# One shared on-chip region for successive tiles, and loads moved into the preceding stage, in an eight-core encoder layer

**Trace summary.** The page is one execution under the profiler, slowest core; times in us unless marked ns, Lnnn a source line. Parts: engine busy times, 40 slices in busy tenths (PEclk is TensorE's granted clock), DMA queues, the critical chain, the costliest instruction groups (busy, mean ns, idle before and its releaser), DMA issues. The chain is left out here.

```text
span 1466.1 us, 22912 instructions; the slowest of 8 cores (1451.9 to 1466.1 us)
## 1 busy us (share of the span) xinstructions
PE 1133.3 (77%) x6768; PEld 536.0 (37%) x6768; DVE 791.1 (54%) x1406; ACT 684.9 (47%) x1157; POOL 450.6 (31%) x570
## 2 busy tenths in 40 slices
PE   0449977942557799889429999999971689999996
PEld 0224433411324444334204444445430234444443
DVE  1887868311653488785102333323330468888875
ACT  1414333401424411885115666666655356666654
POOL 6122312218977511110202323333303012222221
PEclk9979988975889999999759999999995799999998
DMA  9555785679992355455375857786518944544431
GB/s 161 74 72 79 135 154 87 123 145 132 161 176 49 72 120 115 102 121 143 124 114 96 188 106 185 131 171 130 112 36 215 232 128 148 153 161 149 139 116 72
DMA packets 186939, 187.93 MB, mean 128 GB/s; under 512 B 74537, under 2 KB 166569, under 8 KB 184770
## 3 DMA queue, kind: packets, MB, share of 16 engines
q1 hardware_dynamic: 145202, 145.94, 41.3%
q0 software_dynamic: 41616, 40.52, 20.0%
HBM read 165.33 MB, written 60.51 MB: 154 GB/s over the span
## 5 line engine op out<-in xcount | busy, mean ns | idle before, releaser
L1173 ACT ACTIVATE sb_PT<-ps 128x512 bf16<-128x512 f32 (+3 forms) x256 | 138.1, 541 | 133.2 <-PE ps L1242 127.8
L358 PE MATMUL ps<-sb_xt,sb_wu 128*128 128x512 bf16 x768 | 172.3, 384 | 24.2 <-DVE sb_wu L406 20.9
L801 PE MATMUL ps<-sb_xn,sb_wq 128*128 128x512 bf16 (+1 forms) x800 | 179.2, 380 | 8.4 <-DVE sb_sg L930 4.4
L614 POOL TENSOR_TENSOR sb_MMr<-sb_II,sb_sc 128x896 bf16<-128x896 bf16 x64 | 109.2, 1708 | 236.4 <-PE ps L1284 236.4
L261 POOL DMA_DIRECT2D sb_xt<-xT x128 | 68.2, 600 | 187.2 <-PE ps L358 184.3
L1583 PE MATMUL ps<-sb_wgate,sb_h1T 128*128 128x512 bf16 x512 | 119.2, 387 | 7.2 <-DMA sb_wgate<-w_gate 5.9
L1235 PE MATMUL ps<-sb_BT,sb_KT 64*128 64x384 bf16 (+5 forms) x288 | 97.7, 343 | 34.3 <-DMA sb_tab<-g_d 33.8
L1583 PE MATMUL ps<-sb_wout,sb_msT 128*128 128x512 bf16 x512 | 118.7, 386 | 5.0 <-DMA sb_wout<-w_out 3.2
L358 PEld LDWEIGHTS ps<-sb_xt,sb_wu 128*128 128x128 bf16 x768 | 75.8, 99 | 119.7 <-issue 32.9
L614 POOL TENSOR_TENSOR sb_MM<-sb_II,sb_sc 128x896 bf16<-128x896 bf16 x64 | 108.6, 1761 | 24.2 <-PE ps L837 24.2
L801 PEld LDWEIGHTS ps<-sb_xn,sb_wq 128*128 128x128 bf16 x800 | 76.3, 99 | 101.8 <-issue 21.2
(11 more groups left out here) (170 smaller groups left out, 2138.3 us busy)
## 6 DMA issues: line engine op xcount, KB each, us to landing
sb_xt<-xT POOLq DMA_DIRECT2D x128, 128.0 KB, 7.2
sb_xr<-x_own SPq DMA_DIRECT2D x32, 512.0 KB, 5.2
out<-sb_et SPq DMA_DIRECT2D x32, 512.0 KB, 2.7
sb_TZ<-kk_d SPq DMA_DIRECT2D x128, 120.0 KB, 4.4
u_d<-sb_ut SPq DMA_DIRECT2D x16, 512.0 KB, 8.6
sb_U<-u_d SPq DMA_DIRECT2D x64, 128.0 KB, 11.9
sb_xn<-xTn POOLq DMA_DIRECT2D x64, 128.0 KB, 5.9
v_d<-sb_sv SPq DMA_DIRECT2D x34, 192.0 KB, 2.0
```

The source lines that it names most:

```text
L358: ins = q.matmul(B.f32(k), lhsT=wu[:, kt, c0 + ct * 128:c0 + (ct + 1) * 128], rhs=x[:, kt, :], start=(kt == 0), stop=(kt == 7))
L614: return q.tensor_tensor(out=MM[:].rearrange("p k (w c) -> p k w c", w=2), in0=II[:].rearrange("p (w c) -> p w c", w=2).unsqueeze(1).broad ...
L801: ins = q.matmul(B.f32(f)[:, 0:w], lhsT=wq[:, kt, w0 + i * 128:w0 + (i + 1) * 128], rhs=x[:, kt, 0:w], start=(kt == 0), stop=(kt == 7))
L1173: B.emptied(k, q.activation(out=PT[f % 8][0:F.K, 0:F.n], in_=B.f32(k)[0:F.K, 0:F.n], func=AF.Exp))
```

**Starting point.**

- time, median of 3 runs: 1466.71 us (1465.64 to 1467.66)
- time of the profiled execution: 1467.77 us
- its span on the slowest core (cores: 1451.9 to 1466.1): 1466.1 us
- TensorE matmuls busy: 1133.3 us, 77% of the span
- VectorE, ScalarE, GpSimd busy: 791.1, 684.9, 450.6 us
- granted TensorE clock, mean of the slowest core: 0.911

**Reference program.**

```python
def reference(...):
    hn = rms_norm(h, norm_pre)
    u_s, z_s, q, k, v, z_n = jnp.split(hn @ w_in, splits, axis=-1)
    y_s = gelu(s5_bidirectional(u_s, ...))            # linear recurrence in both directions, 32 groups
    y_s = y_s * sigmoid(y_s @ w_glu + b_glu) * silu(z_s)
    y_n = neighborhood_attention_2d(q, k, v, rpb) * silu(z_n)   # 8 heads, 8 x 16 window, position bias
    h = h + rms_norm(concat([y_s, y_n]) @ w_out, norm_post)
    e = rms_norm(p @ w_ple, ple_norm)
    return h + sigmoid(h @ w_ple_gate) * e
```

**Modification.** A region `R` of 22 KB per partition and the table `BT` now live through all four stages. `R` holds, in turn, the parameters of the first stage, tiles of the second (half of U, the z tiles, the bias rows), K and V of the even pairs of heads, and two of the four parts of y; a third part of y goes into the first half of `BT`. With that, three groups of loads are issued earlier. V of the first pair is loaded by the second stage's SyncE program after the store of the second tile of the last q block, and K and Q of the first pair ahead of the last z_n store. Three of the four parts of y are loaded by the third stage at its group 28 of 32, and the fourth at the start of the tail. The bias tables of the two heads of a pair have a semaphore each, so a head's scores wait for its own tables alone. Also, the second quarter of U is issued only once the first has landed, y is stored three groups earlier (the last part apart), and ScalarE waits for `b_glu` after the GELU. The diff, without the renaming of tiles and of arguments:

```diff
-        par = sbt(nc, st, "par", [128, 2, 2144], F32)
+        par = R[:, 0:8576].bitcast(F32).rearrange("p (d c) -> p d c", d=2)
...
-        m1 = sbt(nc, st, "m1", [128, 8, 144], F32)
+        m1 = R[:, 8576:10880].bitcast(F32).rearrange("p (g c) -> p g c", g=8)
         m2 = sbt(nc, st, "m2", [128, 8, 144], F32)
-        yi, yf = [m[:].rearrange("p a b -> p (a b)")[:, 0:NK * 32].rearrange("p (k g) -> p k g", g=32) for m in (m1, m2)]
+        yi, yf = [m.rearrange("p a b -> p (a b)")[:, 0:NK * 32].rearrange("p (k g) -> p k g", g=32) for m in (m1, m2[:])]
...
-def phase_states(c, U, BT, sc, AA, AB, identM, II, ST):
+def load_values(q, d, dr, V, p, strips=range(4)):
+    V = V.rearrange("p (t e) -> p t e", e=192)
+    vs = dr["v_d"].rearrange("t p e -> (t p) e").rearrange("(r a k) e -> k r a e", a=4, k=16)
+    for a in strips:
+        for kr in range(8):
+            nb = 9 if kr < 4 else 8
+            d.start(q.dma_start(out=V[kr * 16:kr * 16 + 16, a:4 * (nb - 1) + a + 1:4, :],
+                                in_=vs[:, kr:8 * (nb - 1) + kr + 1:8, a, 192 * p:192 * p + 192]))
+def phase_states(c, R, U, BT, sc, AA, AB, identM, II, ST, first):
     nc, dr, B = c.nc, c.dr, c.banks
     with ExitStack() as st:
-        U1 = [sbt(nc, st, "U1_%d" % i, [128, 8, 512], BF16) for i in range(2)]
+        U1 = [sbt(nc, st, "U1_0", [128, 8, 512], BF16)[:], R[:, 0:4096].rearrange("p (g c) -> p g c", g=8)]
         MM = [sbt(nc, st, "MM%d" % i, [128, 7, 128], BF16) for i in range(4)]
-        zb = [sbt(nc, st, "zb%d" % i, [128, 512], BF16) for i in range(4)]
+        zb = [R[:, 8704 + 512 * i:9216 + 512 * i] for i in range(4)]
...
-        gt = sbt(nc, st, "gt", [128, 4, 34 * 32], BF16)
+        gt = R[:, 4352:8704].rearrange("p (a c) -> p a c", a=4)
...
             load_u(e, q, 0)
+            d_U[0].wait(e, 15)
             load_u(e, q, 1)
...
                     d_gt.wait(e, 0)
-                    d_g.start(q.dma_start(out=dr["g_d"], in_=gt[:]))
+                    d_g.start(q.dma_start(out=dr["g_d"], in_=gt))
                 for f in fills_at(g):
                     store(e, q, f)
             for i, f in enumerate(late):
                 store(e, q, f)
+                if f == ("q", 7, 1):
+                    B.wait_full(e, ("Z", 95))
+                    for x in fills:
+                        if x[0] == "v":
+                            d_sv[nv[x] % 3].wait(e, nv[x] // 3)
+                    load_values(q, first["v"], dr, R[:, 4352:11264], 0)
+                if f == ("zn", 7, 2):
+                    for x in fills:
+                        if x[0] in ("k", "q") and x[2] == 0:
+                            d_sg[ng[x] % 8].wait(e, ng[x] // 8)
+                    first["kq"].start(q.dma_start(out=R[:, 0:4352], in_=dr["k_d"][0]))
+                    first["kq"].start(q.dma_start(out=BT[:, 0:32, :].rearrange("p a b -> p (a b)"), in_=dr["q_d"][0]))
                 if i == 86:
...
+def gated_part(R, BT, ct):
+    x = (R[:, 0:4096], BT[:, 0:32, :].rearrange("p a b -> p (a b)"), R[:, 4352:8448])[ct]
+    return x.rearrange("p (j c) -> p j c", j=8)
 class Fill:
...
-        KT = many("KT", 2, [128, 4352], BF16)
+        KT = [R[:, 0:4352], sbt(nc, st, "KT1", [128, 4352], BF16)[:]]
         QT = [BT[:, 32 * i:32 * i + 32, :].rearrange("p a b -> p (a b)") for i in range(2)]
-        V = many("V", 2, [128, 36, 192], BF16)
+        Vf = [R[:, 4352:11264], sbt(nc, st, "V1", [128, 36 * 192], BF16)[:]]
+        V = [x.rearrange("p (t e) -> p t e", e=192) for x in Vf]
...
-        d_TZ, d_kq, d_v, d_tab = [[c.loads("%s%d" % (n, i)) for i in range(2)] for n in ("TZ", "kq", "va", "tab")]
+        d_TZ = [c.loads("TZ%d" % i) for i in range(2)]
+        d_kq, d_v = [[first[n], c.loads(n + "1")] for n in ("kq", "v")]
+        d_tab = [c.loads("tab%d" % i) for i in range(4)]
         d_zn, d_mixT = [[c.loads("%s%d" % (n, i)) for i in range(4)] for n in ("zn", "mixT")]
         d_y = c.loads("y")
         s_mm, s_zero, s_pv, s_rec, s_wt = [c.sem("n_" + n) for n in ("mm", "zero", "pv", "rec", "wt")]
         ydv = dr["y_d"].rearrange("(g h) j c -> j h g c", h=16)
         gdv = dr["g_d"]
-        vdv = dr["v_d"].rearrange("t p e -> (t p) e")
         fills = score_fills()
         NF = len(fills)
         LAG = 3
-        N_TAB = 2 * (8 + 4 + 8)
+        N_TAB = 8 + 4 + 8
...
             e = c.sp.on(q)
-            load_kq(e, q, 0)
             for h in range(2):
                 load_tab(e, q, 0, h)
             load_tz(e, q, 0)
-            for a in range(4):
-                load_v(e, q, 0, a)
             load_tz(e, q, 1)
...
                     load_v(e, q, p, g % 8 - 4)
-                if g % 8 == 4 and g >= 8:
+                if g % 8 == 1 and g >= 8:
                     store_y(e, q, g // 8 - 1)
+                if g == 28:
+                    B.wait_full(e, ("s", 191))
+                    wait_values(e, 191)
+                    d_y.wait(e, 23)
+                    for ct in range(3):
+                        d_yg[ct].start(q.dma_start(out=gated_part(R, BT, ct), in_=dr["y_d"][ct * 128:(ct + 1) * 128]))
                 if g % 2 == 1 and g // 2 + 2 < 16:
...
                 B.wait_full(e, ("s", 64 * (p - 1) - 1))
-            d_kq[p % 2].start(q.dma_start(out=KT[p % 2][:], in_=dr["k_d"][p]))
+            d_kq[p % 2].start(q.dma_start(out=KT[p % 2], in_=dr["k_d"][p]))
             d_kq[p % 2].start(q.dma_start(out=QT[p % 2], in_=dr["q_d"][p]))
         def load_v(e, q, p, a):
             if p >= 2:
                 wait_values(e, 64 * (p - 1) - 1)
-            vs = vdv.rearrange("(r a k) e -> k r a e", a=4, k=16)
-            for kr in range(8):
-                nb = 9 if kr < 4 else 8
-                d_v[p % 2].start(q.dma_start(out=V[p % 2][kr * 16:kr * 16 + 16, a:4 * (nb - 1) + a + 1:4, :],
-                                             in_=vs[:, kr:8 * (nb - 1) + kr + 1:8, a, 192 * p:192 * p + 192]))
+            load_values(q, d_v[p % 2], dr, Vf[p % 2], p, (a,))
...
             e.wait_ge(s_zero, 5)
-            d = d_tab[p % 2]
             i = 2 * (p % 2) + h
+            d = d_tab[i]
             src = gdv[16 * (2 * p + h):16 * (2 * p + h) + 16]
...
-            e.wait_ge(d_tab[F.p % 2].sem, 16 * N_TAB * (F.p // 2 + 1))
+            e.wait_ge(d_tab[2 * (F.p % 2) + F.e].sem, 16 * N_TAB * (F.p // 2 + 1))
...
-        ygT = sbt(nc, st, "ygT", [128, 4, 8, 512], BF16)
+        ygT = [gated_part(R, BT, ct) for ct in range(3)] + [sbt(nc, st, "ygT3", [128, 8, 512], BF16)[:]]
...
-        d_yg = [c.loads("ygT%d" % i) for i in range(4)]
...
-            ysrc = dr["y_d"].rearrange("(ct p) j c -> p ct j c", p=128)
+            d_yg[3].start(q.dma_start(out=ygT[3], in_=dr["y_d"][384:512]))
             d_bglu.start(q.dma_start(out=bglu[:], in_=dr["b_glu"]))
-            for ct in range(4):
-                d_yg[ct].start(q.dma_start(out=ygT[:, ct, :, :], in_=ysrc[:, ct, :, :]))
...
             e = c.act.on(q)
-            d_bglu.wait(e, 0)
             for ct in range(4):
                 d_yg[ct].wait(e, 0)
-                q.activation(out=ygT[:, ct, :, :], in_=ygT[:, ct, :, :], func=AF.Gelu_apprx_tanh).then_inc(s_yg, 1)
+                q.activation(out=ygT[ct], in_=ygT[ct], func=AF.Gelu_apprx_tanh).then_inc(s_yg, 1)
+            d_bglu.wait(e, 0)
             for n in range(AHEAD):
...
+        R = sbt(nc, st0, "R", [128, 11264], BF16)
+        BT = sbt(nc, st0, "BT", [128, 64, 128], BF16)
+        first = {n: c.loads(n + "0") for n in ("kq", "v")}
+        d_yg = [c.loads("ygT%d" % i) for i in range(4)]
         with ExitStack() as st:
             CfS = sbt(nc, st, "CfS", [128, 64, 144], BF16)
             sc = sbt(nc, st, "sc", [128, 2, 7, 64], F32)
             II = sbt(nc, st, "II", [128, 128], BF16)
-            BT = sbt(nc, st, "BT", [128, 64, 128], BF16)
             AA = sbt(nc, st, "AA", [128, 2, 32], F32)
             AB = sbt(nc, st, "AB", [128, 2, 32], F32)
-            phase_a(c, BT, CfS, sc, AA, AB, identM, II)
+            phase_a(c, R, BT, CfS, sc, AA, AB, identM, II)
             U = sbt(nc, st, "U", [128, 32, 512], BF16)
             ST = sbt(nc, st, "ST", [128, 2, 32, 64], BF16)
-            phase_states(c, U, BT, sc, AA, AB, identM, II, ST)
-            phase_attend(c, U, CfS, sc, identM, II, ST, BT)
-        phase_tail(c, identM)
+            phase_states(c, R, U, BT, sc, AA, AB, identM, II, ST, first)
+            phase_attend(c, R, U, CfS, sc, identM, II, ST, BT, first, d_yg)
+        phase_tail(c, identM, R, BT, d_yg)
     return nc
```

More of the change, by code:

```diff
@@ L141, in ssm_power, with phase_a @@
     return row[i]
-def phase_a(c, BT, CfS, sc, AA, AB, identM, II):
+def phase_a(c, R, BT, CfS, sc, AA, AB, identM, II):
     nc, dr, B = c.nc, c.dr, c.banks
@@ L548, in sp_prog @@
             e = c.sp.on(q)
-            d_par.start(q.dma_start(out=par[:], in_=dr["ssm_par"].rearrange("d p c -> p d c")))
+            d_par.start(q.dma_start(out=par, in_=dr["ssm_par"].rearrange("d p c -> p d c")))
```

(16 more changed lines are left out.)

**After the run.** The kernel now needs 0.68% less time.

With the change the kernel takes 1459.06 us (median of 16 runs) where the kernel before, beside it, takes 1468.28 us; the ratio is 0.9932, with an interval of 0.9913 to 0.995. Three or four of the 16 runs of either kernel fell into a slower state of the chip; the medians hold them, the ratio compares the others alone. The kernel is some 10 us faster. The profiled execution took 1457.66 us, with spans of 1437.5 to 1455.8 us on its cores.

What follows compares the result with a forecast made beforehand. The change acts at three stage starts, where TensorE idles behind loads, while steady stretches keep their work. Tail -10, start of attention -4 and first U -1 sum to -15 us: 1452 us, range 1443 to 1463.

Steps and rivals of the forecast that it cites:

- Tail: Start of the tail: loads bind it, DMA saturated at 227 GB/s; three parts of y leave it, -10 us.
- two bounds: Tail: GELUs and first gate matmul begin 6 to 8 us sooner; 3.1 MB less at 227 GB/s, at most 14 us.
- Loading the parts at group 28 of attention: Group 28 of attention: the moved loads meet DMA engines with busy digits 5 and 1 and should cost nothing.
- Start of attention: V's 13.56 us wait vanishes, but the second stage closes 13 us later and toeplitz tables bind; net -4 us.
- First U: Wait for U: 2.1 MB at 110 GB/s is 19 us; holding back the second quarter gives about -1 us.

**Why the prediction was right in its direction and range, and where its sum was off.**

It forecast 1452 us, 15 us faster, as the sum of three stage starts; measured were 1459.06 us, a ratio of 0.9932, or about 10 us faster. The main cause of the gain is that three of the four parts of y, 3.1 MB, are no longer loaded at the start of the tail, where the DMA engines are saturated (227 GB/s between 1129 and 1158 us of the kernel before) and TensorE waits for weights: from the start of the tail to the end the median core takes 347.6 us instead of 359.6. The other two terms did not come: the start of attention was forecast to gain 4 us and costs 2.5, and the wait for U gains 0.2 us where 1 was forecast. The sum is off by 5 us and not more because the tail gave 2 us above its forecast.

**Tail, forecast -10 us: right, with -12 us.** The -10 us was picked between two bounds, 6 to 8 us from GELUs that need not wait for y and 14 us from 3.1 MB at 227 GB/s; no step said where between them, so that it came near is in part luck. From the start of the tail to its first `w_gate` matmul the median core took 74.0 us before and 63.5 after. With all of y loaded in the tail again, and all else changed, the kernel took 1.0018 of before, so the rest of the change has no net gain. A run that loads the same 3.1 MB once more at the start of the tail, into tiles that nobody reads, tells the two bounds apart: its GELUs began with the stage, but the stretch was 73.2 us again and the time 1.0013 of before. It is the bytes. The wait that they lengthen is the one for `w_gate`, the last weight of the tail's start: its last load landed 73.8 us after the start of the tail before, 62.5 us after the change and 73.0 us with the dead loads (medians of the cores), and TensorE waited for it 3.1 to 8.4 us on all eight cores before, and on one core (3.7 us) after. In the kernel before the granted clock was at the lower of its two levels, 1.2 GHz, from 1178.6 to 1185.4 us, around that wait, and the first 16 matmuls on `w_gate` took 6.13 us; after the change they took 3.62 us at 2.4 GHz. Most of what the tail gains behind that point (some 1.6 us) is likely this; no run shows it alone.

The reverse, the bytes gone and the GELUs as late as before, was not run. With the change the slowest core still waits 6.41 us for `w_out` and 5.90 us for p behind its first gate matmul (`w_glu`), more than the 7.4 us by which that matmul comes sooner (23.1 and 15.7 us after the start of the tail), so little of the gain should hang on the GELUs (an estimate from these rows). The DMA views of the tail's start (KB each, median us from issue to landing) show the same for `w_gate`: before,

```profile
sb_wgate<-w_gate POOLq DMA_DIRECT2D x8, 256.0 KB, 54.8
```

after,

```profile
sb_wgate<-w_gate POOLq DMA_DIRECT2D x8, 256.0 KB, 45.3
```

and with the dead loads

```profile
sb_wgate<-w_gate POOLq DMA_DIRECT2D x8, 256.0 KB, 51.7
```

The weights come by GpSimd's queue, y and the dead loads by SyncE's; here loads on the one held back the landings on the other. By the Trainium skill (DMA: Bandwidth & Descriptors, section "Issuing engines are not separate DMA queues") transfers started by different engines run on the same 16 DMA engines and interleave; the three landing times agree.

**Loading the parts at group 28 of attention, forecast as free: right.** From 1050 to 1090 us, the stretch in which they load, TensorE is busy 37.69 of 40 us on the slowest core of both traces, while the core's traffic goes from 77 to 131 GB/s. The windows view, before and after (us, busy of PE, PEld, DVE, ACT and POOL, clock, DMA share, GB/s):

```profile
1050.00:1090.00 40.00, 37.69 (x283) 19.15 (x282) 13.72 (x20) 24.80 (x48) 6.84 (x4) 1.00 0.35 77
```

```profile
1050.00:1090.00 40.00, 37.69 (x278) 18.76 (x278) 13.82 (x20) 25.26 (x48) 6.83 (x4) 1.00 0.47 131
```

**Start of attention, forecast -4 us: wrong, it costs 2.5 us.** The forecast was that V's issues hold the last stores back, that K and Q stand ahead of the very last one, that the second stage so closes 13 us later, that the bias tables, issued one by one after the close, slip by as much, and that the toeplitz tables then bind instead of V. The events came in that order, but two sizes were short. The close (from the last projection matmul to the first instruction of attention) takes 20.5 us where it took 4.3, which is 16.2 us more. With K and Q issued behind the last store it takes 13.4 us, so V brings 9.1 us and K and Q 7.1; the forecast had 9.5 us for K and Q and left 3 to 4 for V. And the first toeplitz matmul comes 9.0 us behind the second head's first scores, 2.5 us of them a wait for its tables, so it follows the last projection matmul after 59.2 us; the kernel before, which waited for V, had reached it after 57.5.

Another 0.8 us is lost between that matmul and the end of attention. The granted clock goes with it: on the slowest core it rose from 1.2 to 2.4 GHz 1.8 us after that matmul before, and 4.3 us after it with the change; over the 30 us behind the matmul its mean was 0.97 and 0.94 (medians of the cores). With V, K and Q loaded in attention again it was 0.98, and nothing was lost (319.5 us from that matmul to the end of attention; 319.6 before, 320.4 with the change). That the clock is all of it is not shown.

Most of the price is the order of the issues. With K and Q one store later, the first toeplitz matmul came after 52.0 us, attention ended 4.7 us sooner than in the kernel before, about the 4 us that were forecast, and the kernel took 0.988 of before. With V, K and Q loaded in attention again the first toeplitz matmul came after 57.9 us and the kernel took 0.9901 of before; the intervals of these two ratios overlap, so the 4.8 us between their ends of attention are read from the traces alone. The DMA view shows the size of the one wrong place. The z_n stores of the kernel before:

```profile
zn_d<-sb_sg SPq DMA_DIRECT2D x4, 128.0 KB, 1.9
```

The last z_n store after the change, behind K and Q:

```profile
sb_BT<-q_d SPq DMA_DIRECT2D x1, 1024.0 KB, 9.6
zn_d<-sb_sg SPq DMA_DIRECT2D x1, 128.0 KB, 9.5
```

A store of 128 KB took 9.5 us to land instead of 1.9 (7.2 to 9.5 us on the eight cores), with 2.2 MB ahead of it on its queue, and the next stage began 0.55 us after it had landed. The Trainium skill (DMA: Bandwidth & Descriptors, section "Queues, rings and completion order") states that each DMA engine takes up the descriptors of a ring in their order; the 9.5 us beside Q's 9.6 agree with it.

**First U, forecast -1 us: 0.2 us.** The forecast was that the first quarter of U, 2.1 MB, lands sooner when the second is not issued right behind it. From the last matmul of the first stage to the first that reads U it is 28.0 us before and 27.8 after. The first quarter landed 27.7 us after that matmul before and 27.5 us after the change, the second quarter 47.5 and 53.9 us (medians of the cores): the second had stood behind the first all along, and holding it back made it 6.4 us later and the first 0.2 us sooner.

**What to carry to other kernels.**

A load that moves into the stage that precedes must not stand on the queue ahead of the stores on which that stage closes: moving K and Q by one place, behind the last store, brought the first toeplitz matmul 7.2 us forward and the ratio from 0.9932 to 0.988. At the start of a stage that waits for saturated loads, count the bytes that can be loaded earlier, where the queues have room; an earlier start of one consumer gave nothing here as long as the bytes stayed, as 3.1 MB of dead loads showed by taking back the whole gain. And when a wait disappears from a trace, look for what its loads now push: 13.56 us of waiting for V became 9.1 us at the close of the stage before, and K and Q in the wrong place added 7.1 us.

**What was not expected of the hardware.**

A store of 128 KB behind 2.2 MB of loads on its queue landed as late as those loads, 9.5 us after its issue on the slowest core; such stores took 1.9 us in the kernel before, and 2.7 us with the same loads issued behind them. And 2.1 MB that were issued right behind another 2.1 MB on the same queue did not slow them by more than 0.2 us: the first quarter of U landed 27.7 us after the first stage's last matmul with the second behind it, and 27.5 us with the second held back.
